# A two-layer decoder trunk on 8 cores: eight more weight units of the second layer loaded early, its value products over 128 rows, all low parts of one projection made by VectorE

### What does this kernel compute?

```python
# x: 512 tokens x 2048, float32; layer 0, 16 heads
proj = rms_norm(x) @ w_in                      # c_q 512, c_kv 512, k_rope 64, gate 2048
q = rms_norm(rms_norm(c_q) @ w_q_up); k, v = split(rms_norm(c_kv) @ w_kv_up)
o = dense_causal_attention(rope(q), rope(rms_norm([k, k_rope])), v)
x = x + (o * silu(gate)) @ w_o                 # "wo": 2048 x 2048
# shared keys and values of the second layer, 8 key heads of 64
k, v = split(rms_norm(x) @ w_kv)               # "kvw": 2048 x 1024
# layer 1, 32 query heads of 64, window of 128 tokens, one sink for each head
q, gate = split(rms_norm(x) @ w_in_b)          # "bin": 2048 x 4096
p = softmax_with_sink(rope(rms_norm(q)) @ k_band.T, band mask)
x = x + ((p @ v_band) * silu(gate)) @ w_o_b    # "wob": 2048 x 2048
```

### What does the change do?

Eight places that hold nothing needed at the time take the first eight units of the second layer (`EXTRA`). Five are loaded after the sixth `kup` unit of the first layer's attention, once the first scores are made; three within the `wo` projection. The ring of 22 then holds the units after these, so that 30 are loaded ahead of the second layer. `x1`, `x1_tok` and some buffers of the second layer move to other addresses for it. GpSimd makes no low parts any more; VectorE makes all. GpSimd clears rows 0 to 63 of the own half of `v_b`, and `outputs_b` multiplies 128 rows for both halves, in the order halves outside, output halves inside. `keys_transposed` transposes 128 rows each time; what the added rows give is overwritten or not read.

```diff
@@ -69,6 +68,8 @@
 LAST_A = 2 * RING_A
 RING_B = 10
 RING = RING_B + LAST_A
+EXTRA_EARLY, EXTRA_LATE = 5, 3
+EXTRA = EXTRA_EARLY + EXTRA_LATE
 AHEAD = 3
 ARENA = 207 * 1024
 
@@ -161,9 +162,7 @@
         for u, source in enumerate(self.plain):
             self.place[source] = u
 
-        self.pool_low = [r >= self.start["wo"][0] + 2 * POOL_EVERY and r % POOL_EVERY == 0
-                         for r in range(len(self.src))]
-        self.low = [sum(self.pool_low[r] == self.pool_low[q] for q in range(r + 1)) for r in range(len(self.src))]
+        self.low = [r + 1 for r in range(len(self.src))]
 
     def add(self, name, count):
         index = self.start.setdefault(name, [])
...
@@ -256,23 +255,29 @@
         sq_raw = [place(at, (f"sq_raw{n}", [P, UW], F32))[0]
                   for n, at in enumerate((at_th + 4 * KL * WIN, at_th + 4 * KL * WIN + 4 * UW, at_cq))]
 
-        x_res, x1, x1_tok, xb, x1_sq, acc_1, acc_own, kb_h, kb_l, kv_half, end = place(
-            at_t, ("x_res", [P, KD, WIN], F32), ("x1", [P, KD, WIN], F32), ("x1_tok", [P, D], F32),
+        x_res, x1_tok, at_e = place(at_t, ("x_res", [P, KD, WIN], F32), ("x1_tok", [P, D], F32))
+        x1, at_e2 = place(at_s, ("x1", [P, KD, WIN], F32))
+        xb, x1_sq, acc_1, acc_own, kb_h, kb_l, kv_half, end = place(
+            at_e + 12 * UW,
             ("xb", [P, KD, OWN], F32), ("x1_sq", [P, 2, WIN], F32), ("acc_1", [P, WIN], F32),
             ("acc_own", [P, 2 * OWN], F32), ("kb_h", [P, B_KV, WIN], F32R), ("kb_l", [P, B_KV, WIN], F32R),
             ("kv_half", [P, KW], F32))
+        at_late = at_x1 + 4 * KD * WIN
+        extra = [place(at, (f"extra{n}", [P, UW], F32))[0] for n, at in enumerate(
+            (at_e, at_e + 4 * UW, at_e + 8 * UW, at_cq + 4 * 2 * KL * WIN - 4 * UW, at_e2,
+             at_late, at_late + 4 * UW, at_late + 8 * UW))]
         v_b, kt, kt_sq, k_dup, kp, end = place(
             at_x, ("v_b", [P, 2, KW], F32), ("kt", [P, 2, KW], F32), ("kt_sq", [P, 2, KW], F32),
             ("k_dup", [P, 2, B_KV, 2, HD], F32), ("kp", [P, 4 * B_HEADS * BH], F32))
         assert end <= at_b
         pt_b, end = place(at_x + 4 * 2 * KW, ("pt_b", [P, PAIRS_B, 2, P], F32))
         assert end <= at_b
-        qt, tmp_q, q_sq_b, q_st, end = place(
-            at_t, ("qt", [P, QW], F32), ("tmp_q", [P, 2, S], F32), ("q_sq_b", [P, S], F32),
-            ("q_st", [P, PAIRS_B, 2, OWN], F32R))
-        assert end <= at_t + 2 * 4 * KD * WIN
+        qt, tmp_q, end = place(at_t, ("qt", [P, QW], F32), ("tmp_q", [P, 2, S], F32))
+        assert end <= at_e - 4 * D
+        q_sq_b, q_st, end = place(at_e, ("q_sq_b", [P, S], F32), ("q_st", [P, PAIRS_B, 2, OWN], F32R))
+        assert end <= at_e + 12 * UW
         og_b, _ = place(at_t, ("og_b", [P, KD, OWN], F32))
-        y, _ = place(at_t + 4 * (QW + 2 * S + S), ("y", [P, NB, S], F32))
+        y, _ = place(at_e + 4 * S, ("y", [P, NB, S], F32))
         p_b, g_tmp, th_b, h_b, end = place(
             at_x1, ("p_b", [P, PAIRS_B, WIN], F32), ("g_tmp", [P, G_RING, S], F32), ("th_b", [P, S], F32),
             ("h_b", [P, S], F32))
@@ -372,7 +377,9 @@
 
         def plain(u):
 
-            n = u % RING
+            if u < EXTRA:
+                return extra[u][:, :]
+            n = (u - EXTRA) % RING
             if n < RING_B:
                 return raw_b[:, n, :]
             slot = plan.slot[last_a(n - RING_B)]
@@ -454,18 +461,19 @@
 
             def load_plain(u):
 
-                if u >= RING:
+                v = u - EXTRA
+                if v >= RING:
                     sp.wait_ge(s_used_b, u - RING + 1)
-                elif u >= RING_B:
-                    sp.wait_ge(s_used, used(last_a(u - RING_B)))
-                elif u == 0:
+                elif v >= RING_B:
+                    sp.wait_ge(s_used, used(last_a(v - RING_B)))
+                elif v == 0:
                     sp.wait_ge(s_used, used(unit("vup", 2 * GROUPS_A - 1)))
-                elif u == 4:
+                elif v == 4:
                     sp.wait_ge(s_sc, 2 * A_HEADS)
-                elif u == 7:
+                elif v == 7:
                     sp.wait_ge(s_pv, A_HEADS)
                 name, i = plan.plain[u]
-                sp.dma_start(plain(u), io[name][i]).then_inc(ld_b[u % RING], 16)
+                sp.dma_start(plain(u), io[name][i]).then_inc(s_extra if v < 0 else ld_b[v % RING], 16)
 
             squares = [0]
 
@@ -491,16 +499,24 @@
                     sp.dma_start(masks_f[:, :], io["masks"]).then_inc(s_masks, 16)
                 for _ in range(SQUARES_AFTER.get(r, 0)):
                     load_squares()
+                if (name, i) == ("kup", 5):
+                    sp.wait_ge(s_sc, 1)
+                    for u in range(EXTRA_EARLY):
+                        load_plain(u)
                 if (name, i) == ("wo", RING_A - 1):
                     for m in range(3):
                         residual(m)
-                    for u in range(4):
-                        load_plain(u)
+                    for v in range(4):
+                        load_plain(EXTRA + v)
                 if name == "wo" and RING_A <= i < 2 * RING_A:
-                    load_plain(i - RING_A + 4)
+                    load_plain(EXTRA + i - RING_A + 4)
                     if i == RING_A:
                         residual(3)
-            for u in range(RING_B, len(plan.plain)):
+                if name == "wo" and 2 * RING_A <= i < 2 * RING_A + EXTRA_LATE:
+                    if i == 2 * RING_A:
+                        sp.wait_ge(s_pt, 2 * A_HEADS)
+                    load_plain(EXTRA_EARLY + i - 2 * RING_A)
+            for u in range(EXTRA + RING_B, len(plan.plain)):
                 load_plain(u)
             for g in range(NB):
                 sp.wait_ge(s_y, g + 1)
@@ -619,7 +623,6 @@
             gated_low(A_HEADS - 1)
 
             for j in range(KD):
-                splits(end_wo(j))
                 pool.wait_ge(s_x1sq, j + 1)
                 if j == 0:
                     nc.gpsimd.tensor_copy(acc_1[:, :], x1_sq[:, 0, :]).then_inc(s_acc1, 1)
@@ -630,6 +633,7 @@
             for e in range(2):
                 ins = nc.gpsimd.tensor_copy(acc_own[:, e * OWN:(e + 1) * OWN], acc_1[:, BAND:WIN])
             ins.then_inc(s_accd, 1)
+            link(nc.gpsimd.memset(v_b[0:OWN, 1, :], 0.0))
 
             pool.wait_ge(s_mean1, 1)
             inverse_root(r1[:, :], r1[:, :], 2).then_inc(s_r1, 1)
@@ -1052,10 +1056,8 @@
             done = [0]
 
             def split(r):
+                dve.wait_ge(s_hi, r + 1)
                 name, i = plan.src[r]
-                if plan.pool_low[r]:
-                    return
-                dve.wait_ge(s_hi, r + 1)
                 if name == "ckv" and i >= 2 * KL:
                     src, both = (v.rearrange("p (k c) -> p k c", c=P)[:, :, ROPE:P] for v in (raw(r, UW), high(r)))
                     rest(both, src, both).then_inc(s_lo, 1)
@@ -1968,9 +1970,13 @@
             def landed(name, i):
 
                 u = plan.place[name, i]
-                n = u % RING - XK_UNITS
+                if u < EXTRA:
+                    pe.wait_ge(s_extra, 16 * EXTRA)
+                    return plain(u)
+                v = u - EXTRA
+                n = v % RING - XK_UNITS
                 first = 1 if n < 0 else len(range(n, SQUARES, SQ_RING)) if n < SQ_RING else 0
-                pe.wait_ge(ld_b[u % RING], 16 * (u // RING + 1 + first))
+                pe.wait_ge(ld_b[v % RING], 16 * (v // RING + 1 + first))
                 return plain(u)
 
             def kv_unit(i):
@@ -2039,11 +2045,11 @@
 
                 pe.wait_ge(s_expb, 2)
                 pe.wait_ge(s_ptb_e, g + 1)
-                for e in range(2):
-                    dst = bank[4 + g // 4][e * HD:(e + 1) * HD, (g % 4) * P:(g % 4 + 1) * P]
-                    for c in range(2):
-                        mm = nc.tensor.matmul(dst, v_b[c * OWN:P, c, g * HD:(g + 1) * HD],
-                                              pt_b[c * OWN:P, 2 * g:2 * g + 2, c, e * OWN:(e + 1) * OWN],
+                for c in range(2):
+                    for e in range(2):
+                        dst = bank[4 + g // 4][e * HD:(e + 1) * HD, (g % 4) * P:(g % 4 + 1) * P]
+                        mm = nc.tensor.matmul(dst, v_b[:, c, g * HD:(g + 1) * HD],
+                                              pt_b[:, 2 * g:2 * g + 2, c, e * OWN:(e + 1) * OWN],
                                               start=c == 0, stop=c == 1)
                 mm.then_inc(s_pvb, 1)
 
@@ -2066,9 +2072,9 @@
                     pe.wait_ge(s_mean1, 1)
                 for g in range(2):
                     for t in range(2):
-                        at, n = g * WIN + t * BAND, OWN if t else BAND
-                        mm = nc.tensor.transpose(bank[6 + b % 2][:, at:at + n], k_dup[0:n, t, 2 * b + g, :, :].rearrange(
-                            "p e d -> p (e d)"), ident[0:n, 0:n])
+                        at = g * WIN + t * BAND
```

(2 more changed lines are left out.)

### What did one profiled run look like?

The page is one execution under the profiler, slowest core; times in us unless marked ns, Lnnn a source line. Parts: engine busy times, 40 slices in busy tenths (PEclk is TensorE's granted clock), DMA queues, the critical chain, the costliest instruction groups (busy, mean ns, idle before and its releaser), DMA issues.

```text
span 644.1 us, 8882 instructions; the slowest of 8 cores (633.1 to 644.1 us)
## 1 busy us (share of the span) xinstructions
PE 612.8 (95%) x3388; PEld 466.4 (72%) x3388; DVE 335.3 (52%) x628; ACT 303.7 (47%) x584; POOL 145.9 (23%) x159
## 2 busy tenths in 40 slices
PE   4999999998999897999999989999999999999997
PEld 3688999998999686788887878999943233455432
DVE  4652658867788646553654664476500516631011
ACT  5646475667667536553654745476500313431000
POOL 0380100000000272640913712244510202100000
PEclk9999999999899998999999999999999999999887
DMA  8996566766567230103022067977999999999990
GB/s 258 339 278 185 165 201 192 224 199 196 143 204 207 61 107 1 66 1 107 24 66 66 1 161 264 303 268 217 264 331 335 287 281 313 339 328 327 343 320 22
DMA packets 35786, 128.76 MB, mean 200 GB/s; under 512 B 4000, under 2 KB 4256, under 8 KB 35744
## 3 DMA queue, kind: packets, MB, share of 16 engines
q1 hardware_dynamic: 35744, 128.20, 63.2%
HBM read 127.65 MB, written 0.52 MB: 199 GB/s over the span
## 4 chain that ended last, share of the span: by engine, by line
PE 67%; issue 11%; DVE 6%; POOL 5%; ACT 4%; DMA 4%; SPq 1%; DVEq 0%; POOLq 0%; ACTq 0%
PE bank L1632 18%; PE bank L1999 13%; PE bank L1636 9%; PE bank L1984 5%; DMA raw_a<-in_ckv 3%; PE bank L1988 3%; PE bank L1653 2%; PE bank L1655 2%; PE bank L1654 2%; PE bank L2045 2%; POOL rk L524 2%; PE bank L1901 2%; DMA raw_a<-in_wo 1%; DVE low_a L1038 1%; ACT prob L838 1%
## 5 line engine op out<-in xcount | busy, mean ns | idle before, releaser
L1038 DVE TENSOR_TENSOR low_a<-raw_a,high_a 128x1024 fp32r<-128x1024 f32 x102 | 127.6, 1277 | 59.7 <-ACT high_a L647 59.3
L647 ACT ACTIVATE high_a<-raw_a 128x1024 fp32r<-128x1024 f32 x110 | 112.7, 1053 | 35.5 <-DMA raw_a<-in_wo 22.6
L1632 PE MATMUL bank<-xq,high_a 128*128 128x384 f32 x320 | 96.4, 368 | 0.0
L1636 PE MATMUL bank<-xq,low_a 128*128 128x192 f32 x320 | 78.0, 254 | 0.0
L1632 PE MATMUL bank<-qn,high_a 128*128 128x384 f32 x256 | 74.3, 361 | 1.2 <-POOL low_a L571 1.2
L1636 PE MATMUL bank<-qn,low_a 128*128 128x192 f32 x256 | 62.1, 252 | 1.2 <-POOL qn L596 1.2
L1636 PEld LDWEIGHTS bank<-xq,low_a 128*128 128x128 f32 x320 | 61.7, 194 | 0.0
L1632 PEld LDWEIGHTS bank<-xq,high_a 128*128 128x128 f32 x320 | 60.8, 191 | 0.1
L1653 PE MATMUL bank<-high_a,c_hi 128*128 128x512 f32 x128 | 51.8, 405 | 4.1 <-DVE kr_l L1038 2.4
L1655 PE MATMUL bank<-high_a,c_lo 128*128 128x512 f32 x128 | 50.4, 394 | 0.0
L1654 PE MATMUL bank<-low_a,c_hi 128*128 128x512 f32 x128 | 50.3, 393 | 0.0
(11 more groups left out here) (274 smaller groups left out, 1163.0 us busy)
## 6 DMA issues: line engine op xcount, KB each, us to landing
raw_c<-in_bin SPq DMA_DIRECT2D x34, 512.0 KB, 8.6
raw_a<-in_gate SPq DMA_DIRECT2D x32, 512.0 KB, 3.6
raw_a<-in_wo SPq DMA_DIRECT2D x32, 512.0 KB, 5.3
raw_b<-in_bin SPq DMA_DIRECT2D x30, 512.0 KB, 10.7
raw_c<-in_wob SPq DMA_DIRECT2D x20, 512.0 KB, 11.8
raw_a<-in_qup SPq DMA_DIRECT2D x12, 512.0 KB, 3.7
raw_b<-in_wob SPq DMA_DIRECT2D x12, 512.0 KB, 18.2
raw_a<-in_ckv SPq DMA_DIRECT2D x10, 512.0 KB, 15.3
```

Source lines behind the costliest of these rows:

```text
L647: return nc.scalar.activation(dst, src, ACT.Copy)
L1038: return nc.vector.tensor_tensor(dst, src, high.bitcast(F32), ALU.subtract)
L1632: return nc.tensor.matmul(dst[:, 0:2 * WIN].rearrange("p (a w) -> p a w", a=2), w_hi[:, cols], both, start=first, stop=last)
L1636: return nc.tensor.matmul(dst[:, 0:WIN], w_lo[:, cols], highs, start=False, stop=False)
```

### How fast was the old version?

| what | value |
|---|---|
| time, median of 3 runs | 647.53 us (lowest 647.4) |
| the profiled execution | 645.98 us; span of its slowest core 644.1 us |
| spans of the 8 cores | 633.1 to 644.1 us |
| mean granted TensorE clock, cores 0 to 7 | 0.981, 0.985, 0.996, 0.996, 0.996, 1.0, 0.985, 0.979 |
| busy, share of the span | TensorE 95%, VectorE 52%, ScalarE 47%, GpSimd 23% |
| chain that ended last | TensorE 67%, issue 11%, VectorE 6%, GpSimd 5%, ScalarE 4%, DMA 4% |
| read from HBM by a core | 127.65 MB |

### What did the forecast say?

The prediction took TensorE to bound the kernel where the change acts: 647.5 - 1.2 - 3.4 - 0.2 = 642.7 us, set to 643.5 as the clock may take part back; 8 in 10 between 639 and 648.5.

### Did it help?

The edit saved 1.2% of the run time.

| | before | after |
|---|---|---|
| median | 647.46 us (4 runs) | 639.24 us (638.28 to 640.14, 4 runs) |
| ratio of the means | | 0.9881, interval 0.9853 to 0.9908 |
| profiled execution; span of its slowest core | 645.98; 644.1 us | 638.63; 636.6 us |
| spans of the 8 cores | 633.1 to 644.1 us | 630.7 to 636.6 us |
| mean granted clock, lowest core | 0.979 | 0.996 |

One of the four executions of the kernel before took 669.91 us in a slower state and is not in the ratio, and executions of the experiments above 670 us are left out of their medians.

The account below looks back on a forecast made before the run.

Parts of the forecast that it names:

- the direction: Whole kernel: somewhat faster, 643.5 us from 647.5; within 2% at 0.92, faster by over 2% at 0.06.
- the range: Whole kernel's time: between 639 and 648.5 us, 8 in 10.
- The term that was mis-sized: Second layer's value products: 64 passes at 130 ns, about 8.8 us in place of 12.2, 3.4 us less.
- The step that missed: Second layer's weight loads: eight units loaded sooner only widen an unused lead of some ten microseconds; zero gain.
- the 4.0 forecast: Whole kernel's gain: from 647.5 to 643.5 us, after allowing that part of the summed gain comes back through the clock.
- a low clock that comes some 30 us sooner: Last stage, strongest way to the other side: 50 us at 0.81 become 80, adding some 6 us; time 650.
- The low parts of VectorE: First output projection: splits moved from GpSimd end one wait of TensorE, 1.2 us less.
- VectorE had room: First output projection: VectorE, busy 22.8 of 39 us, has room for six more splits.
- The key transposes: Key transposes, changed to 128 rows each: perhaps 0.2 us less.

### Why the direction and the range were right and the size was half

**The main cause: products of one shape.** The kernel is faster because the products of probabilities and values in the second layer's attention, which lie on the chain, take 3.65 us in place of 12.23. This was shown on another chip, where all kernels are slower: the new products put alone into the kernel before gave 660.3 us for 666.8, and in a second set 660.1 for 665.1; the whole change gave 659.6 there, and the change with the old products 664.4. Nothing else in the change moved the time by more than 1 us; on the four cores that did not set the time there, the rest of the change cost 1.7 to 3.1 us on the mean.

**What stays open on the chip of the measured times.** There the granted clock differed as well: 0.81 from about 590 us on four cores before, and 1.00 to 630 us on all after. From the first value product to TensorE's end the kernel before took 58.6 us on core 7, at the low clock, and 50.4 us on core 3, at the full one. So by estimate a full clock alone would have taken 8.2 us off core 7, about as much as the short products (8.6 us); and since the last loads landed at up to 631.3 us, both together give no more than either. Whether the short products themselves kept the clock up there was not shown: on the other chip the clock fell under every kernel.

**Why they were long.** Each product over 128 rows was followed by one over 64. With 128 rows everywhere, in the old order, 32 passes took 1.80 us; with 64 rows kept and the change of shape after every second product only, 2.79 us; with the change after each, 5.62 us; in the new kernel 1.75 us. So it is the change of shape between neighbours that costs, not the 64 rows and hardly the order. With 64 rows kept, each change cost 0.15 us in the new order and 0.26 us in the old. The Trainium skill, "TensorEngine Tiling (Array Packing)", Key Properties, says that changing the tiling mode, and not just the tile, drains TensorE. The measured loss at each change fits that; that a drain is what fills it no trace here shows.

**The term that was mis-sized.** The prediction took 130 ns for a pass of one shape, from the transposes just before (123 ns), and so 3.4 us of gain. Measured were 55 to 59 ns and 8.6 us. The transposes load 128 x 128 weights and write all 128 output rows; the products load 128 x 64 and write one half. Which of these makes the transposes slower was not run. The kernel's own weight units, 64 outputs wide too, were the nearer rows: four passes of 512 columns in 0.86 us is 0.42 ns a column for a pass, and 128 columns of that are 54 ns.

**The step that missed: the loads do bind.** The prediction put the loads at nothing, as eight units loaded sooner would only widen a lead that nobody uses. They gave nothing, but the lead was not safe. On core 7 before, the work from the first value product to TensorE's end took 58.6 us; on core 2 after, 51.0 us. The difference of 7.6 us is worked out as follows. The products give 8.6. The 40 weight units and the gate's columns in this stretch ran before at a clock of 0.81 for the most part (41.7 and 4.65 us), and after at 1.00, where 40 units would take 34.3 us (0.86 each) and the columns take 4.0: 8.1 more. But the units took 43.3 us and not 34.3, because TensorE waited for loads: 9.0 back, of which TensorE's waits on loads are 6.0, and most of the rest is the start after each wait (1.08 us for a unit alone, 0.86 in a row). 8.6 + 8.1 - 9.0 = 7.7, the 7.6 within the rounding.

**Luck in the range.** The measured 639.24 us lies 0.24 us inside the lower end of the range. The gain of 8.2 us is twice the 4.0 forecast, and it is not larger because the loads, priced at nothing, took back 9.0 us of TensorE's time on the slowest core. That two misses pulled opposite ways kept the time in the range.

**The clock.** The forecast allowed for a low clock that comes some 30 us sooner; that did not occur, and the changed kernel's cores stayed at 1.00 to 630 us. This matters less than it seems: core 7 with the short products and the low clock would by estimate have ended TensorE's work at 639.9 - 8.6 = 631.3 us, and the loads let core 2 end it at 632.5 at the full clock. On the four cores that had the full clock before, the mean span hardly moved, 636.2 to 636.0 us, for the same reason: the last loads land no sooner.

**Why loading eight units early gave nothing.** The eight places are read once and not filled again. While TensorE reads them no place of the ring comes free, and the queue fell to 54 GB/s for 10 us and 232 GB/s for the next 10, where it had moved 341 and 331. That is 3.9 MB less, or more than seven units: nearly all that was loaded ahead. Without the extra places, on the other chip, the pause went (345 GB/s on core 4) and the last load of core 7 landed at 628.3 us, against 630.3 with them in an execution whose products began 3.0 us later. So eight units loaded beforehand, 12 us of the queue's time at 1.5 us each, did not bring the last of them sooner.

**The low parts of VectorE.** The prediction took off 1.2 us for the wait on GpSimd in the first layer's output projection. That wait is gone (1.2 to 5.4 us by core, 18.8 over the eight) and waits on VectorE's join and low part took its place (1.8 to 3.8 us, 22.2 over the eight): nothing gained. VectorE had room on the average of the stage, as forecast, but in this stretch the units also arrive late: ScalarE waits for `raw_a` and VectorE for ScalarE. On the other chip the changed kernel has such waits on all eight cores and without the extra places on two, so the three loads put between the projection's own are the likely reason. The key transposes, priced at 0.2 us, were not run by themselves.

### What carries over to other kernels?

When products of 64 and 128 rows alternate, pad the short ones with zero rows, or at least group them by shape: padding, with GpSimd clearing the rows ahead of time, took two thirds of the products' time off. Price a small product from rows of the same weight width, not from the nearest one in time. Places outside a ring that are filled once shift the loads but don't extend the ring: the queue pauses while they are read (filling them again was not tried); and a lead of loads that looks idle should be measured against the gain elsewhere, since a shorter TensorE path uses it up.

### What was not expected of the hardware?

At the full clock the recorded matmul pass of these products has a median of 273 ns before and after, and the weight load 133 and 137 ns, while the distance from pass to pass fell from 176 to 55 ns: the durations of single records told nothing of the cost, only the distance from one to the next did. The change of shape is seen beside the products too: the five weight units that follow the first group took 4.44 us after the mixed ones and 4.29 us after the uniform ones, which is the same 0.15 us.
